# Attention scores of two heads in two row halves of TensorE, and a residual computed one row tile per pass

**Profile.** How to read it: one execution, slowest core, us unless ns; L and a number is a source line. 1 busy time by engine, 2 the same in 40 slices (tenths; PEclk the granted TensorE clock), 3 DMA queues, 4 the chain that set the end, 5 groups by cost and what they waited for, 6 DMA issues and landing times.

```text
span 1055.4 us, 15139 instructions
## 1 busy us (share of the span) xinstructions
PE 911.9 (86%) x5750; PEld 608.3 (58%) x5750; DVE 385.3 (37%) x849; ACT 246.6 (23%) x491; POOL 190.1 (18%) x134
## 2 busy tenths in 40 slices
PE   2889999998989998696699898989888798888684
PEld 2567877876767646585566565655554455544331
DVE  7575545555646456765511102020110200101006
ACT  2424435456455442211100001000100001001012
POOL 5413133223122124467000000000000000000013
PEclk9999999999999998899799899999999999999998
DMA  8162326421243511506799999999999999999935
GB/s 221 38 203 80 79 79 196 122 71 50 61 138 105 218 29 66 165 1 231 289 383 385 368 389 398 395 397 398 393 397 395 395 397 393 397 398 393 394 98 194
DMA packets 141201, 258.57 MB, mean 245 GB/s; under 512 B 9592, under 2 KB 50568, under 8 KB 141040
## 3 DMA queue, kind: packets, MB, share of 16 engines
q1 hardware_dynamic: 135856, 248.71, 65.4%
q10 hardware_dynamic: 4032, 5.18, 1.4%
q0 software_dynamic: 1280, 4.23, 1.2%
HBM read 250.82 MB, written 15.68 MB: 253 GB/s over the span
## 4 chain that ended last, share of the span: by engine, by line
PE 47%; SPq 29%; DVE 12%; issue 5%; DMA 3%; ACT 3%; POOL 0%; DVEq 0%; ACTq 0%; POOLq 0%
SPq L434 17%; SPq L438 11%; PE ps L1464 8%; PE ps L1227 5%; PE ps L1229 5%; PE ps L1228 5%; PE ps L1434 4%; PE ps L1496 4%; PE ps L1255 3%; PE ps L1291 3%; DMA ring<-in_w_dram 2%; PE ps L1263 2%; PE ps L1348 2%; PE ps L1349 2%; PE ps L1350 2%
## 5 line engine op out<-in xcount | busy, mean ns | idle before, releaser
L1464 PE MATMUL ps<-ring,xg 128*64 128x256 f32 x2048 | 237.0, 388 | 30.3 <-DMA ring<-in_w_dram 29.2
L1464 PEld LDWEIGHTS ps<-ring,xg 128*64 128x64 f32 x2048 | 148.8, 140 | 127.5 <-DMA ring<-in_w_dram 43.8
L1152 DVE TENSOR_TENSOR hm<-silu,ps 128x256 f32<-128x256 f32 x32 | 13.5, 422 | 383.6 <-PE ps L1464 383.6
L1434 PE MATMUL ps<-oh,parts 128*128 128x256 bf16 (+2 forms) x960 | 100.6, 263 | 25.1 <-DVE oh L1114 25.1
L1434 PEld LDWEIGHTS ps<-oh,parts 128*128 128x128 bf16 x960 | 78.9, 103 | 45.3 <-DVE oh L1114 22.1
L581 POOL DMA_INDIRECT yg<-y_by_slot,destu x8 | 7.7, 957 | 524.1 <-SPq L487 522.0
L789 ACT ACTIVATE ysb<-ps 128x512 f32<-128x512 f32 x32 | 19.1, 597 | 287.6 <-PE ps L1496 287.6
L1227 PE MATMUL ps<-hT_hi,w_lo 128*128 128x512 f32 x192 | 77.1, 402 | 0.0
L549 POOL TENSOR_TENSOR w_lo<-w_raw,w_hi 128x1024 fp32r<-128x1024 f32 x21 | 50.8, 2418 | 145.8 <-ACT w_hi L604 145.8
L1229 PE MATMUL ps<-hT_hi,w_hi 128*128 128x512 f32 x192 | 75.1, 391 | 0.0
L1228 PE MATMUL ps<-hT_lo,w_hi 128*128 128x512 f32 x192 | 75.0, 390 | 0.0
(11 more groups left out here) (222 smaller groups left out, 1267.3 us busy)
## 6 DMA issues: line engine op xcount, KB each, us to landing
ring<-in_w_dram SPq DMA_DIRECT2D x80, 2048.0 KB, 19.8
w<-in_w_dram SPq DMA_DIRECT2D x16, 2048.0 KB, 19.8
w_raw<-in_w_in_dram SPq DMA_DIRECT2D x24, 512.0 KB, 3.9
g_raw<-in_w_in_dram SPq DMA_DIRECT2D x16, 512.0 KB, 4.0
wout<-in_w_out_dram SPq DMA_DIRECT2D x1, 4096.0 KB, 13.1
y_by_slot<-ysb ACTq DMA_DIRECT2D x64, 64.0 KB, 4.8
h<-in_x_dram SPq DMA_DIRECT2D x4, 512.0 KB, 5.3
negf<-forget_sums SPq DMA_DIRECT2D x8, 256.0 KB, 4.3
```

Of the source, the lines that this page charges most:

```text
L1434: mm = pe.matmul(ps[:, dk // 2, (dk % 2) * 256 + cols.start:(dk % 2) * 256 + cols.stop], parts[:, c, t, dk * P:(dk + 1) * P], oh[:, t, col ...
L1464: mm = pe.matmul(ps[64 * half:64 * half + 64, 4 + c, 0:256], xg[:, k, q * CAP:(q + 1) * CAP], w[:, k * FE + half * 256:k * FE + half * 256 ...
```

**Old kernel.**

| quantity | value |
|---|---|
| time, median of 3 runs | 1057.54 us (1056.95 to 1057.78) |
| span of the profiled execution | 1055.4 us |
| TensorE matmul, busy | 911.9 us (86%) |
| VectorE, busy | 385.3 us (37%) |
| ScalarE, busy | 246.6 us (23%) |
| L1255, scores, TensorE busy, 128 instructions | 43.8 us |
| TensorE busy in 105 to 218 us (113 us) | 112.2 us, granted clock 1.00 |
| TensorE busy in 218 to 395 us (177 us) | 164.8 us |
| waits for ScalarE's `wc` ahead of `turn`, L1263, 30 to 400 us | 6.1 us in 9 waits |
| DMA share in 540 to 1055 us | 0.98 |
| chain that ended last, shares | PE 47%, SyncE's queue 29%, DVE 12% |

**Reference program.**

```python
h = layer_norm(x, ln_in_g, ln_in_b)
proj = h @ w_in        # q,k,v,forget | q,k,v | two gates
# forgetting branch, blocks of 128 queries
p = softmax(where(causal, q @ k.T * 64**-0.5 + F[q] - F[k], -inf));  y_fox = p @ v
# stick-breaking branch
z = q @ k.T * 64**-0.5
a = where(strict, exp(log_sigmoid(z) + suffix_sum(log_sigmoid(-z))), 0);  y_sb = a @ v
merged = sigmoid(g_fox) * (y_fox @ w_up_fox) + sigmoid(g_sb) * (y_sb @ w_up_sb)
h = layer_norm(alpha * h + merged @ w_out, ln1_g, ln1_b)   # needs h = the residual
h = layer_norm(alpha * h + moe(h), ln2_g, ln2_b)           # top group, top 2 experts
```

**Modification.** The queries of two heads now stand in one tile `qT`, 64 rows for each head, copied by one ScalarE instruction in place of two. Each score matmul contracts over the 64 rows of its head alone, rows 0 to 63 or rows 64 to 127 of the array. The two memsets are gone. The input is normalised in place in `h`. The gain and the offset of the residual are applied to one row tile at the end of each of the four forgetting passes, between `copy_k` and `copy_v`, and ScalarE no longer waits for them ahead of the first pass. The load of the next gain and offset rows moves to behind the stick-breaking refills.

```diff
-        qz = at("qz", r[3], [P, 2, S])
+        qT = at("qT", r[3], [P, S])
...
+            sp.wait_ge(rows_used, TT)
+            sp.dma_start(rows[:, 0, :], ln1_g[0].partition_broadcast(P)).then_inc(rows_in[1], 16)
+            sp.dma_start(rows[:, 1, :], ln1_b[0].partition_broadcast(P)).then_inc(rows_in[1], 16)
             fill_pieces(CUTS[1:])
...
                 act.wait_ge(q_mm, n)
-                for a in range(2):
-                    rows_ = slice(64 * a, 64 * a + 64)
-                    act.activation(qz[rows_, a, :], ps[rows_, 5, :], ACT.Copy, scale=SCALE).then_inc(q_sb, 1)
-
-            act.wait_ge(qz_zero, 2)
+                act.activation(qT[:], ps[:, 5, :], ACT.Copy, scale=SCALE).then_inc(q_sb, 1)
...
-            act.wait_ge(rows_used, 1)
             with act.Fori(0, PAIRS) as j:
...
-                    normalise(t - 1, h[:, t - 1, :], xn[:, t - 1, :]).then_inc(xn_ok, 1)
+                    normalise(t - 1, h[:, t - 1, :], h[:, t - 1, :]).then_inc(xn_ok, 1)
...
-            for t in range(TT):
-                a = st.mark(dve.tensor_tensor(h[:, t, :], xn[:, t, :], rows[:, 0, :], ALU.mult))
-            for t in range(TT):
-                st.wait(a - (TT - 1) + t)
-                ins = dve.tensor_tensor(h[:, t, :], h[:, t, :], rows[:, 1, :], ALU.add)
...
+            def residual(own, t):
+
+                row = h[:, bass.ds(t, 1), :].rearrange("p o d -> p (o d)")
+                own.done(dve.tensor_tensor(row, row, rows[:, 0, :], ALU.mult))
+                dve.tensor_tensor(row, row, rows[:, 1, :], ALU.add).then_inc(rows_used, 1)
...
                     dve.wait_ge(score, 8 * it + 8)
                     copy_k(it + 2)
+                    if fox:
+                        residual(own, j)
                     dve.wait_ge(pv_mm, 4 * it + 4)
                     copy_v(it + 2)
...
-                        pe.matmul(ps[:, a, 0:W], qz[:, a, i * P:(i + 1) * P], kT[:, 0:W],
+                        own = slice(HD * a, HD * a + HD)
+                        pe.matmul(ps[:, a, 0:W], qT[own, i * P:(i + 1) * P], kT[own, 0:W],
                                   start=True, stop=True).then_inc(score, 1)
```

More of the change, by code:

```diff
@@ L137, in build @@
         mg_lo = at("mg_lo", b1, [P, KT, S], F32R)
-        xn = at("xn", b1, [P, TT, D])
         parts = at("parts", b1 + 16 * KB, [P, 3, TT, D], BF16)
@@ L252, in build @@
         consts = sem("consts")
-        qz_zero = sem("qz_zero")
         dve_s = sem("dve_s")
@@ L388, in _ @@
             sp.dma_start(wupf[:], w_up_fox[0].rearrange("(k p) n -> p k n", p=P)).then_inc(wupf_in, 16)
-            sp.wait_ge(rows_used, 1)
-            sp.dma_start(rows[:, 0, :], ln1_g[0].partition_broadcast(P)).then_inc(rows_in[1], 16)
-            sp.dma_start(rows[:, 1, :], ln1_b[0].partition_broadcast(P)).then_inc(rows_in[1], 16)
             def refill(it, qkv, fox):
@@ L841, in normalise @@
                 return dve.tensor_scalar(dst, src, mv[:, t, 0:1], lnt[:, 1, t:t + 1], ALU.subtract, ALU.mult)
-            dve.memset(qz[64:128, 0, :], 0.0).then_inc(qz_zero, 1)
-            dve.memset(qz[0:64, 1, :], 0.0).then_inc(qz_zero, 1)
             for t in range(TT):
@@ L849, in _ @@
                     rstd(t - 1, t - 1)
-                    normalise(t - 1, h[:, t - 1, :], xn[:, t - 1, :]).then_inc(xn_ok, 1)
+                    normalise(t - 1, h[:, t - 1, :], h[:, t - 1, :]).then_inc(xn_ok, 1)
             rstd(TT - 1, TT - 1)
-            normalise(TT - 1, h[:, TT - 1, :], xn[:, TT - 1, :]).then_inc(xn_ok, 1)
+            normalise(TT - 1, h[:, TT - 1, :], h[:, TT - 1, :]).then_inc(xn_ok, 1)
             dve.wait_ge(inT_in, 32)
@@ L883, in _ @@
             dve.wait_ge(xn_ok, TT)
-            for t in range(TT):
-                a = st.mark(dve.tensor_tensor(h[:, t, :], xn[:, t, :], rows[:, 0, :], ALU.mult))
-            for t in range(TT):
-                st.wait(a - (TT - 1) + t)
-                ins = dve.tensor_tensor(h[:, t, :], h[:, t, :], rows[:, 1, :], ALU.add)
[L889 to L892, removed]
-            dve.wait_ge(f_out, 16)
-            OWN = {True: 8 + 8 + 8, False: 32}
+            dve.wait_ge(f_out, 16)
+            def residual(own, t):
+                row = h[:, bass.ds(t, 1), :].rearrange("p o d -> p (o d)")
+                own.done(dve.tensor_tensor(row, row, rows[:, 0, :], ALU.mult))
+                dve.tensor_tensor(row, row, rows[:, 1, :], ALU.add).then_inc(rows_used, 1)
+            OWN = {True: 8 + 8 + 8 + 1, False: 32}
             def attend(j, it, fox, last):
@@ L1215, in _ @@
                 for k in range(KT):
-                    mm = pe.transpose(ps[:, k, t * P:(t + 1) * P], xn[:, t, k * P:(k + 1) * P], ident[:])
+                    mm = pe.transpose(ps[:, k, t * P:(t + 1) * P], h[:, t, k * P:(k + 1) * P], ident[:])
             mm.then_inc(xt_ok, 1)
@@ L1279, in gate_tile @@
                     if c == 0:
-                        pe.wait_ge(q_sb, 2 * it + 2)
+                        pe.wait_ge(q_sb, it + 1)
                     else:
```

**Estimate beforehand.** TensorE was taken to bound the kernel through the attention. Savings of 9.5 (scores), 4.9 (residual) and 1.8 us (query copy) sum to 16 us, less 2 taken back by the stick-breaking chain: 1043.5 us, range 1034 to 1052.

**Effect.** The edit saved 1.6% of the run time.

The changed kernel took 1041.44 us (median of 4 runs, 1037.52 to 1042.93) against 1057.66 us before (4 runs, 1056.95 to 1058.69): 16.2 us faster. The ratio estimated from all the runs is 0.9835, 95% interval 0.9813 to 0.9857; the quotient of the two medians, 0.9847, lies inside it. The profiled execution has a span of 1038.9 us, 16.5 us less than before.

The account below looks back on a forecast made before the run.

Parts of the forecast that it names:

- TensorE's savings reach the end: Expert weights after attention: they start only when attention and merge end, so what TensorE saves should reach the end.
- The score term: Score matmuls of the eight passes: row halves share the array, saving 8.6 to 11 us, taken as 9.5.
- three steps in place of four: Each pair of score matmuls: only head 0's second instruction runs beside head 1's first, saving 1.1 us a pass.
- the case in which the halves share fully: Score matmuls: both row halves share the array fully, giving 1034 us.
- strongest way to be slower: Score matmuls: no sharing, 64 mode switches drain 0.15 us each, 10 us, plus longer waits: 1064 us; slower given 0.03.
- the saving of 6.7 us: What is saved outside the scores: 4.9 us for the residual and 1.8 us for the query copy.
- The residual term: Ahead of the first pass: VectorE's eight operations go, and with them a 3.4 us wait and 1.5 us of half-speed matmuls: 4.9 us.
- The side statement: Residual tile in a pass: its 2.3 us falls where the next two gate projections, 10 us, cover it.
- The query-copy term: Ahead of the last `probT` copy: a query copy 0.6 us shorter, for which TensorE waits three times, saves 1.8 us.
- The part taken back by the stick-breaking chain: Stick-breaking passes: the chain, for which TensorE already waits 6.1 us, may take back 2 us.

Follow-up runs that it names:

- the score part alone: The kernel before with one query copy into `qT` and the two row halves, the residual still ahead of the first pass: 1043.21 us, ratio 0.9862 to the kernel before.
- the residual part alone: The changed kernel with zero-padded score planes and two query copies as before, the residual made tile by tile: 1053.67 us, ratio 0.9961 to the kernel before.

**Why the prediction was right.**

**The main cause.** The kernel became 16.2 us faster (1057.66 to 1041.44 us). The largest part comes from the scores of two heads, which stand in two row halves of TensorE and run at the same time, in a part of the kernel that TensorE bounds. With the residual in the passes and nothing else changed the kernel took 1053.67 us against 1057.62, 4.0 less. With the row halves too, but the queries still copied by two instructions, it took 1047.02 against 1058.62, 11.6 less, so the row halves add 7 to 8 us. The one query copy adds the last 5 us or so; the intervals leave both figures some 3 us to either side. Row halves and one copy without the moved residual gave 1043.21 against 1057.62. With everything changed, but head 1's matmul held back until head 0's had ended, the kernel took 1069.56 us, 28.1 more than without the hold. Of these some 10 us are the hold's own 0.3 us in 32 pairs, and the rest is about the 17 us of columns that no longer run together. So the gain of the row halves is the sharing: a half-height matmul takes as long as a full-height one (median 482 and 483 ns).

**That TensorE's savings reach the end: right.** The passes got 17.5 us shorter, the up-projection started 16.9 us earlier, and the span kept 16.5 us, though the expert weights, which fill the DMA queues, follow.

**The score term, 9.5 us: the size was right, its mechanism was not.** The prediction reasoned that a float32 matmul is two instructions, issued head 0 then head 1, so that only head 0's second could run beside head 1's first: "three steps in place of four". The step failed. The trace shows two matmuls starting together and the other two together behind them, two steps in all, and with every pair issued twice a pass grew by 2.2 us, just the two steps' columns. Full sharing should give 2.15 us in a pass (1280 columns, two steps fewer of 0.84 ns each), 17 us in eight. But an undisturbed forgetting pass fell only from 38.2 to 36.9 us, 1.27 us, 10.2 in eight. The other 0.9 us is some 0.2 us in each of four blocks, and it comes with going to half-height matmuls and back, as a second pair straight behind the first added its columns and no more. By blocks the pairs of 512, 384, 256 and 128 keys lost about 0.2, 0.35, 0.15 and 0.15 us. The prediction had no such term in its sum, and the two errors cancelled: that 9.5 us came so near is luck. It had given 1034 us for the case in which the halves share fully; they did, and the kernel took 1041.4. A cost of the change stood only in its strongest way to be slower, as 0.15 us, for which no row stood, for each of 64 changes, where there are 32 blocks. That case was said to give 1064 us; as it was worded, 10 us for the changes and 3 more than the savings give back, it adds up to 1070.5, and 1064 comes out only if the saving of 6.7 us is taken off. The Trainium skill, "TensorEngine Tiling (Array Packing)", Key Properties, has both: tiles can load weights and multiply in parallel, and a change of tiling mode drains TensorE. The trace agrees with the first (43.8 us of score time became 25.9 with instructions of the same length) and fits the second: the weight loads, which otherwise run ahead, stop for 0.35 us ahead of the half-height pair.

**The residual term, 4.9 us: right where it was counted.** The prediction took VectorE's residual work away from ahead of the first pass, with TensorE's wait of 3.4 us for it and slow matmuls behind. The first forgetting pass shortened by 6.3 us, 1.3 of them the scores; the 5.1 us left are the wait of 3.4 us and 1.7 us of half-speed matmuls behind it (the granted clock from 56 to 95 us went from 0.96 to 1.00). The side statement, that a tile's 2.3 us in a pass would be covered, was mis-sized. A tile takes 4.5 us there, since its second operation takes 3.30 us in place of 1.22 beside GpSimd's splits. Three of the four tiles are covered all the same. The fourth makes VectorE late for the first stick-breaking pass, whose chain is longer: that pass takes 43.12 us, and 41.06 us with the score part alone. So the residual part is worth 4.0 us alone and some 2 us beside the faster scores (1043.21 to 1041.44 us).

**The query-copy term, 1.8 us: right mechanism, too small.** ScalarE copies the queries in one instruction in place of two, 0.6 us less ahead of the last `probT` copy, for which TensorE waits three times. The waits for the last `probT` copy fell from 4.7 to 2.5 us, as forecast. But with the copy split in two again the kernel took 1047.02 us, 5.6 us more (4.6 when each is set against its own timing of the kernel before), of which the waits are 2.2. The rest goes with half-speed stretches: in the profiles the changed kernel had the full clock at the start of the last three stick-breaking passes, and with two copies it had a granted clock of 0.72, 0.72 and 0.50 in the 6 us around those starts. Each such stretch costs up to 1.8 us.

**The part taken back by the stick-breaking chain, 2 us: too small.** Faster scores let TensorE reach the chain of VectorE and ScalarE sooner and wait for it. TensorE's waits for ScalarE's exponentials rose from 6.1 to 10.2 us. With the score part alone they were 8.3 us, so about half of the 4.1 us is the last residual tile.

In the forecast's terms the runs gave 10.2 us for the scores in place of 9.5, 5.1 for the residual in place of 4.9, 5.6 for the query copy in place of 1.8, and 4.1 taken back in place of 2: 16.8 us, or 15.8 with 4.6 for the query copy, where 16.2 were measured. What was too small on one side (score sharing, query copy with its clock) and missing or too small on the other (change of mode, longer waits) nearly balances, which is why 1043.5 us lies 2 us from the measured 1041.4. The forecast that the kernel gets faster rested on the right causes; that the number is so close is in part luck.

**What to carry to other kernels.**

Where two products contract over 64 rows each, put them into the two row halves, one straight after the other with no wait between: the float32 pairs of this kernel then ran fully side by side (a pair of 384 columns in two steps of 0.32 us, not four). Take off a fixed 0.15 to 0.35 us for every group that stands between full-height matmuls, as measured here, so widen the groups rather than scatter them: the 512-wide pairs gained 0.64 us each, the 128-wide ones 0.07. Look also at what stands ahead of the last operation that the engine waits for: one copy of 0.6 us less there was worth about 5 us, more than half of it beside stretches at the half clock that did not come. And work moved off a critical place onto an engine with time to spare must be priced at its new place, with the neighbours that it meets there: 2.4 us of VectorE work had become 4.5.

**What the runs showed of the hardware.**

- A half-height pair behind full-height matmuls took about 0.2 us beyond its columns until the next operation started, whatever its width (1.06, 0.85, 0.63 and 0.42 us for 512, 384, 256 and 128 columns), and nothing extra when a second pair followed directly (0.65 us for 384 columns, two steps of 0.32). Against the zero-padded pair in the same place the loss was 0.35 us for the pair directly between full-size matmuls and 0.15 to 0.2 us for the three behind the column-split `values`. Holding head 1 back until head 0's semaphore had come cost 0.3 us a pair.
- VectorE's `h<-h,rows`, with both inputs in SBUF, took 1.22 us alone and 3.30 us beside GpSimd's subtraction, which itself went from 2.40 to 3.09 and 3.38 us. The Trainium skill, "SBUF — State Buffer", SBUF: two separate sides, describes the port pair that the two engines share as an exclusive lock, held for a whole instruction by the one that starts first. The trace agrees: VectorE's first operation ends at 205.70, GpSimd's split then needs its 2.40 us until 208.1 (recorded end 207.95), VectorE ends one operation's length behind that, at 209.03, and GpSimd's next split, recorded from 207.92, ends at 211.30, 2.3 us after that.
- The length of TensorE's wait at the end of a stick-breaking pass does not alone decide the clock. After waits of 1.6 us the granted clock fell at 7 of 9 starts of the next pass (in the kernel before, with the residual part alone, and with the query copy in two). After waits of 0.8 us it fell at 0 of 3 in the changed kernel, 1 of 3 with the scores alone, 2 of 3 with every pair twice and 3 of 3 with one head after the other. What else decides it stays open, and with it how much of the 16.2 us is the clock's: each kernel has one profile.
